# Three norms on one core: the second token tile's last products by column halves, row turns in between, high parts first

**Profiler page.** One profiled execution on the slowest core, in us unless ns is written; L12 is line 12 of the kernel. 1 busy time (PEld: TensorE's weight loads), 2 busy tenths in 40 slices (PEclk: granted clock), 3 DMA queues, 4 the chain that ended last, 5 costly groups with the idle time before them and its releaser, 6 DMA issues.

```text
span 1695.0 us, 26902 instructions
## 1 busy us (share of the span) xinstructions
PE 1631.9 (96%) x10312; PEld 1392.9 (82%) x10312; DVE 1270.3 (75%) x2044; ACT 967.3 (57%) x1342; POOL 72.6 (4%) x46
## 2 busy tenths in 40 slices
PE   7999889998999999999999999999998989999997
PEld 2777679998999888888888888788888778788886
DVE  3668766999888999987777666776667887676666
ACT  5546655554555454555555555655556867655556
POOL 0000007520000000000000000000000000000000
PEclk9999889999999999999999999999999999999999
DMA  8644235446555455566655555455543533555552
GB/s 336 253 173 160 90 120 192 162 166 208 192 185 191 174 192 213 193 255 219 219 208 210 214 198 197 152 199 192 197 179 139 223 124 128 202 199 179 198 195 75
DMA packets 53266, 317.86 MB, mean 188 GB/s; under 512 B 5937, under 2 KB 6097, under 8 KB 19218
## 3 DMA queue, kind: packets, MB, share of 16 engines
q1 hardware_dynamic: 51954, 310.08, 51.3%
q0 software_dynamic: 1184, 6.05, 0.9%
HBM read 306.65 MB, written 9.47 MB: 186 GB/s over the span
## 4 chain that ended last, share of the span: by engine, by line
PE 79%; DVE 14%; ACT 4%; DMA 2%; issue 1%; SPq 0%; DVEq 0%; ACTq 0%; POOL 0%
PE pb L923 78%; DVE w_lo L1992 4%; DVE ar L1992 4%; ACT ar L1524 2%; DVE ar L2004 2%; DVE ar L2373 1%; ACT w_hi L1524 1%; DVE ar L2370 1%; DMA raw<-in_wall 1%; DMA ar<-acs_keep 1%; DVE ar L2377 1%; ACT L1524 0%; DVE ar L2148 0%; DVE ar L2008 0%; DVE sm L2226 0%
## 5 line engine op out<-in xcount | busy, mean ns | idle before, releaser
L1992 DVE TENSOR_TENSOR w_lo<-raw,w_hi 128x1024 fp32r<-128x1024 f32 x471 | 577.0, 1225 | 174.5 <-ACT w_hi L1524 143.2
L1524 ACT ACTIVATE w_hi<-raw 128x1024 fp32r<-128x1024 f32 x498 | 528.7, 1062 | 153.2 <-PE pb L923 112.8
L923 PE MATMUL pb<-HX,w_hi 128*128 128x256 f32 (+1 forms) x2752 | 509.1, 332 | 7.6 <-DVE HX L1992 3.4
L923 PEld LDWEIGHTS pb<-HX,w_hi 128*128 128x128 f32 x2752 | 413.8, 192 | 50.9 <-issue 3.9
L923 PE MATMUL pb<-w_hi,HC 128*128 128x512 f32 (+1 forms) x1648 | 444.5, 391 | 2.9 <-DVE HC L2004 1.8
L923 PEld LDWEIGHTS pb<-w_hi,HC 128*128 128x128 f32 x1648 | 302.7, 189 | 64.0 <-issue 3.9
L1524 ACT ACTIVATE ar<-pb 128x256 f32<-128x256 f32 (+2 forms) x320 | 152.6, 477 | 328.5 <-PE pb L923 226.0
L1992 DVE TENSOR_TENSOR ar<-ar 128x512 bf16<-128x512 bf16 (+9 forms) x506 | 268.6, 566 | 43.8 <-ACT ar L1524 19.9
L923 PE MATMUL pb<-HX,w_lo 128*128 128x256 f32 x1952 | 279.8, 284 | 2.5 <-DVE w_lo L1992 2.2
L923 PEld LDWEIGHTS pb<-HX,w_lo 128*128 128x128 f32 x1952 | 264.4, 192 | 14.5 <-DVE w_lo L1992 3.3
L923 PE MATMUL pb<-w_lo,HC 128*128 128x512 f32 (+1 forms) x824 | 253.2, 389 | 0.0
(11 more groups left out here) (148 smaller groups left out, 674.3 us busy)
## 6 DMA issues: line engine op xcount, KB each, us to landing
raw<-in_wall SPq DMA_DIRECT2D x257, 1024.0 KB, 4.8
ar<-in_wmod SPq DMA_DIRECT2D x24, 512.0 KB, 4.3
act_keep<-ar SPq DMA_DIRECT2D x28, 256.0 KB, 5.6
ar<-act_keep SPq DMA_DIRECT2D x28, 256.0 KB, 5.0
x<-in_wmod SPq DMA_DIRECT2D x8, 512.0 KB, 5.6
ar<-in_bigrows POOLq DMA_DIRECT2D x2, 1024.0 KB, 5.1
ar<-acs_keep POOLq DMA_DIRECT2D x2, 1024.0 KB, 9.0
x<-in_x SPq DMA_DIRECT2D x1, 1024.0 KB, 12.1
```

Source lines behind the costliest of these rows:

```text
L923: return e.matmul(o, l, r, start=start, stop=stop, skip_group_check=True)
L1524: a.did(e.activation(out, in_, func, scale=scale, **kw), sig)
L1992: v.did(e.tensor_tensor(out, a_, b_, op), sig)
```

**Timings so far.**

- time, median of 3 runs: 1695.77 us (1695.45 to 1696.73)
- span of the profiled execution: 1695.0 us
- mean granted TensorE clock: 0.988
- TensorE (PE) busy: 1631.9 us, 96%
- VectorE (DVE) busy: 1270.3 us, 75%
- ScalarE (ACT) busy: 967.3 us, 57%
- GpSimd (POOL) busy: 72.6 us, 4%
- DMA: 317.86 MB, 188 GB/s

**Task.**

```python
def rmsnorm(x, g):
    xf = x.astype(jnp.float32)
    y = xf * lax.rsqrt(jnp.mean(xf * xf, axis=-1, keepdims=True) + EPS)
...
    for i in range(DEPTH):
        h = h + 0.5 * swiglu(rmsnorm(h, ffn1_norm[i]), ffn1_w_gate[i], ffn1_w_up[i], ffn1_w_down[i])
        n = rmsnorm(h, mix_norm[i])
        proj = n @ w_in[i]
        u, v, z, xbc, dt_raw = jnp.split(proj, IN_SPLITS_2, axis=-1)
...
        h = h + jnp.concatenate([ya, yb], axis=-1) @ w_out[i]
        h = h + 0.5 * swiglu(rmsnorm(h, ffn2_norm[i]), ffn2_w_gate[i], ffn2_w_up[i], ffn2_w_down[i])
```

**Patch.** For the three norms the second tile's last four units are now taken as two whole units, then the first 512 columns of the last two units, then their other 512 columns. Seven blocks of the first tile are turned ahead of unit three's second column half, and one more block of it and four of the second tile ahead of unit four's. The turned blocks 4 to 7 get PSUM banks of their own (6, 7, 2, 5). VectorE adds the second tile's residual as 512, 256 and 256 columns. The first weight unit behind the norm begins with the products that need only the high part of `HX` and takes those with its low part later, with the last four turns in between. On ScalarE the roots of both tiles, with the second tile's squares, and the parts of the third unit come behind the eight high parts. The product that spreads the inverse root comes one or two units later in the feed-forward stages, and behind the dt product in the mixer. GpSimd makes the low parts of the first two units of each of the three stages (six in all). Semaphores for mean and root in the mixer are merged (not shown).

```diff
-           | set(range(U_PEER + 20, U_PEER + 25)))
+           | set(range(U_PEER + 20, U_PEER + 25)) | {U_FFN1, U_FFN1 + 1, U_XBC, U_XBC + 1, U_FFN2, U_FFN2 + 1})
...
+BY_COLUMNS = (N_F1, N_MIX, N_F2)
...
-        def rows_bank(k):
-
+        def rows_bank(j, k):
+
+            if j in BY_COLUMNS and k >= 4:
+                return PB[(6, 7, 2, 5)[k - 4]][:, 0:256]
             return PB[k // 4 * 2 + k % 2][:, k // 2 % 2 * 256:k // 2 % 2 * 256 + 256]
...
+                if j in BY_COLUMNS:
+                    last_by_columns(us, banks, lhs, j)
+                    return
                 for n in range(4):
-                    if n == 2 and j in (N_F1, N_MIX, N_F2, N_PLE):
+                    if n == 2 and j == N_PLE:
                         t.wait_ge(s_res, result(j, 0, 1))
-                        turn_rows(0, range(4))
+                        turn_rows(j, 0, range(4))
                     t.did(tok_half(us[n], 1, banks, lambda i: lhs(n, i), False, n == 3), s_used)
                 if j == N_PEER:
                     turn_normed(0)
+
+            def tok_columns(u, i, banks, lhs, a_, b_, last):
+
+                hi, lo = parts(u)
+                o, l = PB[banks[2 * i + a_ // 512]][:, a_ % 512:a_ % 512 + b_ - a_], lhs(i)
+                mm(o, l[0], hi[:, a_:b_], False, False)
+                mm(o, l[1], hi[:, a_:b_], False, False)
+                return mm(o, l[0], lo[:, a_:b_], False, last)
+
+            def last_by_columns(us, banks, lhs, j):
+
+                def columns(n, a_, b_):
+                    return tok_columns(us[n], 1, banks, lambda i: lhs(n, i), a_, b_, n == 3)
+
+                for n in range(2):
+                    t.did(tok_half(us[n], 1, banks, lambda i: lhs(n, i), False, False), s_used)
+                for n in (2, 3):
+                    ins = columns(n, 0, 512)
+                t.did(ins, s_col)
+                t.wait_ge(s_res, result(j, 0, 1))
+                turn_rows(j, 0, range(4))
+                if j == N_F1:
+                    t.wait_ge(s_gcp, 2)
+                elif j == N_MIX:
+                    t.wait_ge(s_sum, ffn_summed(0, 10, 1))
+                else:
+                    t.wait_ge(s_fl, TB_Y + 8)
+                turn_rows(j, 0, (4, 5, 7))
+                t.did(columns(2, 512, 1024), s_used)
+                t.wait_ge(s_res, result(j, 1, 0))
+                turn_rows(j, 0, (6,))
+                turn_rows(j, 1, range(4))
+                t.did(columns(3, 512, 1024), s_used)
+
+            def first_of(j, hi, lo, sums, others, low_made):
+
+                def highs(ks):
+                    for k in ks:
+                        t.wait_ge(s_nh, both_turned(j, k))
+                        mm(sums, hi[:, k, :], HX[:, 0, k, :], k == 0, False)
+                        t.wait_ge(*low_made)
+                        mm(sums, lo[:, k, :], HX[:, 0, k, :], False, k == 7 and others is not sums)
+
+                def lows(ks):
+                    for k in ks:
+                        t.wait_ge(s_nl, both_turned(j, k))
+                        ins = mm(others, hi[:, k, :], HX[:, 1, k, :], False, k == 7)
+                    return ins
+
+                highs(range(4))
+                t.wait_ge(s_third, BY_COLUMNS.index(j) + 1)
+                turn_rows(j, 1, (4, 5))
+                lows((0,))
+                t.wait_ge(s_res, result(j, 1, 1))
+                turn_rows(j, 1, (6, 7))
+                lows((1,))
+                highs((4, 5))
+                lows((2, 3))
+                highs((6, 7))
+                return lows(range(4, 8))
...
-            def turn_rows(i, ks):
+            def turn_rows(j, i, ks):
 
                 for k in ks:
-                    ins = e.transpose(rows_bank(k)[:, i * 128:(i + 1) * 128], x[:, i, k * 128:(k + 1) * 128], ident)
+                    ins = e.transpose(rows_bank(j, k)[:, i * 128:(i + 1) * 128], x[:, i, k * 128:(k + 1) * 128], ident)
                     if i:
                         t.did(ins, s_nt)
 
             def turn_rest(j):
 
                 t.wait_ge(s_res, result(j, 1, 0))
-                turn_rows(1, range(4))
+                turn_rows(j, 1, range(4))
                 t.wait_ge(s_res, result(j, 1, 1))
                 for k in range(4, 8):
-                    turn_rows(0, [k])
-                    turn_rows(1, [k])
+                    turn_rows(j, 0, [k])
+                    turn_rows(j, 1, [k])
...
+                elif j in BY_COLUMNS:
+                    ins = first_of(j, hi, lo, out, out, LOW[u])
                 else:
                     t.wait_ge(*LOW[u])
                     for k in ks:
-                        t.wait_ge(s_nl, both_turned(j, k) if j else group_turned(1, k % 2))
+                        t.wait_ge(s_nl, group_turned(1, k % 2))
                         ins = mm3(out, (hi[:, k, :], lo[:, k, :]), [HX[:, s_, k, :] for s_ in range(2)], k == 0, k == 7)
...
-                    t.wait_ge(*LOW[u])
-                    for k in range(8):
-                        t.wait_ge(s_nl, both_turned(j, k))
-                        mm(out, hi[:, k, :], HX[:, :, k, :], k == 0, k == 7)
-                        ins = mm(out[:, 0:256], lo[:, k, :], HX[:, 0, k, :], False, k == 7)
+                    ins = first_of(j, hi, lo, out[:, 0:256], out[:, 256:512], LOW[u])
...
             def ffn(base, j, n0):
-                turn_rest(j)
 
                 def mids(c, m, i):
                     t.wait_ge(s_ml, mid_made(n0, c, m))
...
                             t.wait_ge(s_sum, ffn_summed(n0, c - 1, p))
                         for m in range(2):
                             feat_pair(at[p] + m, (P67 if p else P45)[:, m, :], j if c == p == m == 0 else None)
-                        if c == p == 0:
-                            inverse_rows(j)
+                            if c == m == 0 and p == 1:
+                                inverse_rows(j)
...
-            turn_rest(N_MIX)
             for c in range(6):
                 if c >= 2:
                     t.wait_ge(s_xb, c - 1)
...
                     feat_half(U_XBC + 2 * c + m, PB[4 + c % 2][:, m * 256:(m + 1) * 256],
                               N_MIX if c == m == 0 else None)
                 if c == 0:
-                    inverse_rows(N_MIX)
                     t.wait_ge(s_dw, 1)
                     for k in range(8):
                         ins = mm3(PB[6][0:16, 0:256], [dtp[:, s_, k, :] for s_ in range(2)], [HX[:, s_, k, :] for s_ in range(2)],
                                   k == 0, k == 7)
                     t.did(ins, s_dt)
+                    inverse_rows(N_MIX)
...
+            def norm_by_columns(j, last, scr_):
+
+                ahead(last - 2)
+                halves_squared(j, 0, scr_, (0,))
+                ahead(last - 1)
+                halves_squared(j, 0, scr_, (1,))
+                for k in range(8):
+                    a.wait_ge(s_nt, both_turned(j, (2, 3, 2, 3, 4, 5, 6, 7)[k]))
+                    if k in (2, 3):
+                        a.wait_ge(s_nl, both_turned(j, k - 2))
+                    act(HX[:, 0, k, :], rows_bank(j, k), ACT.Copy, scale=norm_gain(j, k), sig=s_nh, free=True)
+                halves_squared(j, 1, scr_)
+                for i in range(2):
+                    act(root_[:, i:i + 1], rs[:, 2 * i + 1:2 * i + 2], ACT.Sqrt, bias=part[:, i:i + 1], sig=s_std)
+                ahead(last)
+
             def norm(j, last, scr_):
 
 
+                if j in BY_COLUMNS:
+                    norm_by_columns(j, last, scr_)
+                    return
...
+            def norm_by_columns(j, last, add):
+
+                v.wait_ge(s_t0, j + 1)
+                add(0, 0, 512, s_res)
+                add(0, 512, 1024, s_res)
+                v.wait_ge(s_col, BY_COLUMNS.index(j) + 1)
+                add(1, 0, 512, s_res)
+
+                def lows(ks):
+                    for k in ks:
+                        v.wait_ge(s_nh, both_turned(j, k))
+                        stt(HX[:, 1, k, :], rows_bank(j, k), norm_gain(j, k), HX[:, 0, k, :].bitcast(F32), MUL, SUB, sig=s_nl,
+                            free=True)
+
+                lows(range(1))
+                v.wait_ge(s_used, used(last))
+                add(1, 512, 768, s_third)
+                add(1, 768, 1024, s_res)
+                lows(range(1, 8))
+                ahead(last)
+                for i in range(2):
+                    inverse(j, i)
+                ts(half_inv, root_, 0.5)
...
+            def gated_columns(i, a_, b_, sig, gate_, yo):
+                xx, yo = x[:, i, a_:b_], yo[:, 0:b_ - a_]
+                tt(yo, PB[2 * i + a_ // 512][:, a_ % 512:a_ % 512 + b_ - a_], gate_[:, a_:b_], MUL)
+                tt(xx, xx, yo, ADD, sig=sig)
+
             def gated(i, gate_, yo):
 
-                v.wait_ge(s_grow, 16 if gate_ is gate else 32)
+                v.wait_ge(s_grow, 16)
                 for hf in range(2):
-                    xx = x[:, i, hf * 512:(hf + 1) * 512]
```

(71 more changed lines are left out.)

**Outcome.** The edit hardly moved the run time (+0.35%).

The changed kernel took 1702.54 us (median of 6 runs, 1701.49 to 1703.66); beside it the kernel before took 1695.69 us. The ratio is 1.0035, with a 95% interval of 1.0025 to 1.0046: slower by about 6 us by the ratio (6.85 us by the medians), outside the range given. The profiled execution's span went from 1695.0 to 1701.1 us.

What follows compares the result with a forecast made beforehand. TensorE, 96% busy, was taken to bound the kernel. Losses of about 2.5 us (middle norm) and 0.3 us (first) and a gain of about 0.4 us (last) summed to +2.4 us: 1698.0 us, range 1694.0 to 1701.0.

Steps and rivals of the forecast that it cites:

- the term for the middle norm: Middle norm: dt product starts later and the inverse product follows it; about 2.5 us lost net.
- The dt product's start: Middle norm, TensorE: the dt product, begun at 1283.26 us before, would begin near 1285.2 us.
- The high part that ends the eight: Middle norm, ScalarE: the last of the eight high parts was estimated at 1277.5 us.
- VectorE's chain: Middle norm: behind the third unit's low part (1.23 us), VectorE does the inverses and the dt low part.
- The dt product itself: Middle norm, TensorE: the sum moved the dt product's start and had no term for a longer product.
- The inverse product: Middle norm, TensorE: it would follow the dt product instead of preceding it, entered at 0.6 us.
- The first norm: First norm: by the middle norm's sum the third unit waits for its high part; loss about 0.3 us.
- The last norm: Last norm: no table load needed; the third unit, behind the inverse product before, gains about 0.4 us.
- The gain in the first unit: Behind the middle norm: first weight unit through at about 1278.3 us instead of 1280.03; 1.7 us gained.
- The strongest way to the other side: Table load and squares slip into ScalarE's gaps, gains of 1 to 1.7 us stay: about 1692 us; chance of faster 0.12.

**Why the prediction was wrong.**

**The main cause of the outcome** is ScalarE's new order of work at the middle norm. The roots of both tiles, the table load in front of them and the third unit's high part come behind all eight high parts, and the small dt product, next on TensorE behind the second unit, needs what comes behind those. TensorE waited 4.70 us there. With ScalarE's order alone put near that of before (and the table loaded ahead, by a root of a constant), and the column halves, the turns, the split products and GpSimd's low parts kept, the wait was gone, the stretch from the middle norm to the last took 195.31 us (195.32 before, 200.26 changed), and the kernel took 1697.08 us beside 1698.08 us for the kernel before, a ratio of 0.9997 with an interval from 0.9987 to 1.0006, against 1.0035 for the change as it was made.

**The direction and the path were foreseen, the size was not.** The prediction added up to a loss of 2.4 us and called a difference within 0.2% the likeliest; the spans differ by 6.1 us. The step that failed is the term for the middle norm, forecast at 2.5 us and measured at 4.94. Three of its parts were too small and one too large.

- *The dt product's start* was put 1.9 us later than before (1285.2 against 1283.26); it came 2.86 us later (1287.60, less the 1.48 us by which the whole stretch was late). The high part that ends the eight was forecast to the tenth of a microsecond (1277.5, measured 1278.99 less 1.48). What was too short came behind it. From there to the end of the third unit's low part the sum has 5.8 us (2.2 for squares and roots, 1.28, 1.06 and 1.23 for table load, high and low part); it took 6.34 (1278.99 to 1285.33). The 2.2 us are those of before, in which only the second tile's root stood; the first tile's root now comes there too (both in 0.63 us). With the gaps between the operations that makes 0.6 of the 0.9 us. For VectorE's chain from there to the dt low part's end the sum leaves 1.9 us; it took 2.2 us (1285.33 to 1287.55), just as it had before (1280.85 to 1283.06).
- *One operation of that chain*, on a 128 x 128 block, took 0.73 us in both kernels where the next one took 0.29, while GpSimd's masking of a weight tile ran beside it. With the dt weights' parts alone made first the masking was over by then, and both took 0.29 us. The Trainium skill, "SBUF — State Buffer", section "SBUF: two separate sides", says that GpSimd and certain VectorE operations, those with two inputs in SBUF among them, share one pair of ports, which the one that starts first holds for its whole length. The trace agrees in kind: 0.73 against 0.29 us here, and 1.11 against 0.69 us for a sum of two tiles beside a low part on GpSimd.
- *The dt product itself* was put at its old length. It took 4.16 us instead of 3.04, since behind the idle 4.70 us the granted clock was 0.50, the lower of its two levels, for 2.6 us. From the start of the dt product to the product behind it 4.00 us passed instead of 2.89: 1.1 us that a sum over durations at full clock can't hold. With the idle time taken away the product took 2.92 us.
- *The inverse product*, the one that spreads the inverse root, was put at its duration, 0.6 us. It overlaps the product behind it and cost 0.36 us, from its start to the third unit's, as it had ahead of the dt product before (1282.90 to 1283.26). This error of 0.24 us went the other way and hid a part of the others.
- *What the late roots delay further on* was not in the sum. The change as made has 0.6 us of such later loss (176.36 us from the third unit to the last norm, 175.75 before). With the dt weights' parts alone made first, the third unit began 3.7 us earlier, although the inverse product ahead of it now waited 2.15 us for the same roots; and 2.1 us of that went again behind it, where a turn of the dt rows waited 1.59 us.

**The first norm** was forecast at a loss of 0.3 us and lost 1.27, the second term that was mis-sized. The prediction carried the middle norm's sum over to it. But at the middle norm each of the two last quarters of the residual is one operation, at the first norm two: four of 0.42 to 0.43 us, which VectorE did ahead of its second low part, and ScalarE's fourth high part waited 1.83 us for that, TensorE 1.80 us. With the second low part put ahead of them the stretch took 188.10 us instead of 189.60. The same wait was followed by a clock at one half for 3.4 us, but by the trace the fallen clock was not what held the third unit: its high part was ready only at 1095.3 us, when TensorE had been done for 0.3 us. Putting ScalarE's order back without touching the wait left the stretch at 189.42 us: TensorE then had no wait ahead of the third unit, and the slow products set the pace.

**The last norm** was forecast at a gain of 0.4 us and gained 0.50. It has no small product like the dt one and needs no table load; its third unit waited 0.23 us for ScalarE and still began 0.77 us earlier behind the residual update than before (14.65 us against 15.42).

**The gain in the first unit** of weights behind the middle norm was right too: through at 1278.3 by the prediction, near 1278.4 measured (1279.85 less 1.48), against 1280.03 before. It was real, and it ended in front of a wait.

**The strongest way to the other side,** that squares and table load slip into ScalarE's gaps, did not come: the idle gaps of 0.7 us between its high parts were there, but the order of calls puts the squares behind the eighth. With the table loaded ahead, by a root of a constant where ScalarE was idle, the stretch behind the middle norm took 199.66 us instead of 200.26 (the kernel 1699.66 us, 1.0023 of before). The Trainium skill, "ScalarE: Activation LUTs", section "Table sets: the hidden batching unit", advises to batch calls by the set of functions that one load brings in. The trace agrees that a load counts: 1.28 us between the last square and the first root of the middle norm, and none at the last norm, where the last load ahead, at 1439.91 us, was for a root.

**GpSimd's six low parts** were left out of the sum. Nothing measured speaks against that: alone in the kernel before they gave 1.0004 (0.9995 to 1.0014), which still leaves room for a loss of up to 2.4 us, and there the third unit behind the middle norm began as early as before.

**What to carry to other kernels.**

When a change hurries one engine past a hole, list what each other engine now does later and who reads it: the first consumer behind the hurried stretch ends the gain, and once it is served the next consumer of the same late value does. A wait that grows on the busiest engine is to be priced with what the clock does behind it, read from a stretch of the trace where it fell. Undoing the order of one engine alone, with all the new work left in, separates the work from its order in a single run.

**What the hardware showed that was not expected.**

- At the first norm the clock fell to 0.50 for 3.4 us behind a single wait of 1.80 us, with shorter ones ahead of it; with the second low part put ahead of the residual's last columns, and no wait above 0.36 us in the first unit, it stayed at 1.00. At the middle and the last norm waits of 0.68 and 0.55 us at the same place were followed by no fall; nor were, in the kernel before, the waits of 1.51 and 0.80 us ahead of the first norm's turns. What sets the fall apart is not shown.
- At the middle norm the dt product took 2.89 and 2.92 us in two kernels where no wait stood ahead of it, and 4.52, 4.16 and 4.89 us behind waits of 3.83, 4.70 and 5.01 us.
- A fallen clock can stand beside another limit of the same length: at the first norm the slow products ended at 1095.1 us and ScalarE's high part of the third unit at 1095.3, and taking away ScalarE's part alone won 0.2 us (189.42 us for the stretch instead of 189.60). The fall alone was not taken away in any run.
- With the dt weights' parts made first, a low part of a unit on VectorE took 2.11 us instead of 1.23 while GpSimd's masking, which began 0.06 us earlier, ran beside it for 1.09 us. In the changed kernel the low part began 0.16 us earlier than the masking and took its 1.23 us, and the masking took 2.02.
